# Hybrid attention and RG-LRU layer on eight cores: order of the tile loads, a wait for x tiles 4 to 7, and the last two jobs' transposes between output tiles

## What was changed

- x tiles 0 to 3 are loaded at once; tiles 4 to 7, and all behind them in SP's stream, are issued only when five of the eight ada pieces have been used by TensorE.
- The later x tiles (four for each group, two groups ahead) stand in SP's order at the unit "T" of the group, no longer eight units before its "n".
- The transposes of jobs 38 and 39 leave the loop over the steps and stand on TensorE before output tiles 2 and 4. VectorE's finish of job 39 and the two copies move between the output tiles too, and so do the loads of output tiles 3 to 6 and the stores of the two jobs on SP.
- Output tiles use three pairs of PSUM banks. Bank 7 stays for the transposes. Tile 2 waits for the last sums, and tile i for the eviction of tile i - 3.
- ScalarE starts on the output tiles after the last value matmul, no longer after the last finish.

```diff
--- before.py
+++ after.py
@@ -408,7 +408,7 @@
 
     T_AFTER = {}
     for J in range(NJ):
-        T_AFTER.setdefault(min(job_end(J) - 1 + (16, 16, 16, 20, 26)[J % NJOB], 8 * NST - 1), []).append(J)
+        T_AFTER.setdefault(job_end(J) - 1 + (16, 16, 16, 20, 26)[J % NJOB], []).append(J)
 
 
     V_AFTER = {}
@@ -620,11 +620,15 @@
                 e.dma_start(out=vh[p][:, 16:40, :].rearrange("p a b -> p (a b)"), in_=v_d[h][:, 2080:5200]).then_inc(ld_v2[p], 16)
                 e.dma_start(out=gatt[p].rearrange("p a b -> p (a b)"), in_=g_d[h]).then_inc(ld_g[p], 16)
 
-            for ti in range(8):
+
+            for ti in range(4):
+                tile_load(ti)
+            e.wait_ge(mod_mm, 5)
+            for ti in range(4, 8):
                 tile_load(ti)
             for k in range(3):
                 table(k)
-            for part, j, a in merged(("load", "n", -8), ("table", "p", 1), ("kq", "p", 4), ("t", "t", 3), ("P", "P", 3), ("K", "K", 3),
+            for part, j, a in merged(("load", "T", 0), ("table", "p", 1), ("kq", "p", 4), ("t", "t", 3), ("P", "P", 3), ("K", "K", 3),
                                      ("V", "V", 3), ("G", "G", 4), ("L", "L", 3), ("first", "g", 3), ("heads", "s", 1)):
                 if part == "load":
                     for ti in range(4 * a + 8, min(4 * a + 12, 36)):
@@ -728,6 +732,9 @@
 
             for J in range(NJ):
                 h, jb = divmod(J, NJOB)
+                if J >= NJ - 2:
+                    for i in (3, 4) if J == NJ - 2 else (5, 6):
+                        out_load(i)
                 e.wait_ge(mixo_ok, J + 1)
                 e.dma_start(out=mix_d[h * 128:(h + 1) * 128, jb * 512:(jb + 1) * 512], in_=mixo[J % 2]).then_inc(st_mixo[J % 2], 16)
                 if jb == 4 and h + 2 < 8:
@@ -747,9 +754,11 @@
                     e.wait_ge(st_mixo[1], 16 * (NJ // 2 - 2))
                     for i in range(3):
                         out_load(i)
+            for i in range(7, 12):
+                out_load(i)
             e.wait_ge(st_mixo[0], 16 * NJ // 2)
             e.wait_ge(st_mixo[1], 16 * NJ // 2)
-            for i in range(3, 20):
+            for i in range(12, 20):
                 out_load(i)
             e.wait_ge(st_nst, 16)
             e.wait_ge(st_nk, 16 * 8)
@@ -987,9 +996,9 @@
                     e.wait_ge(av_mm, n - NE + 1)
                 e.activation(out=Et[n % NE][:, :, 0:nq], in_=psum[:, 2 * ss_:2 * ss_ + 2, 0:nq], func=AF.Exp, scale=0.125).then_inc(e_ok, 1)
 
-            e.wait_ge(att_ok, NJ)
+            e.wait_ge(av_mm, 8 * NST)
             for i in range(20):
-                pb = (i % 4) * 2
+                pb = (i % 3) * 2
                 pso = psum[:, pb:pb + 2, :].rearrange("p a b -> p (a b)")
                 e.wait_ge(out_mm, i + 1)
                 v = T.mark(e.activation(out=junk2, in_=pso, func=AF.Square, accum_out=ss_e[:, i:i + 1]))
@@ -1253,7 +1262,7 @@
 
                     if J % NJOB == 4:
                         finish(J - 1)
-                    if J % NJOB != 3:
+                    if J % NJOB != 3 and J < NJ - 1:
                         finish(J)
                 for J in T_AFTER.get(n, []):
                     store(J)
@@ -1264,8 +1273,13 @@
 
             e.wait_ge(gmod_ok, 1)
             for i in range(20):
+                if i == 2:
+                    store(NJ - 2)
+                    finish(NJ - 1)
+                elif i == 4:
+                    store(NJ - 1)
                 j = 0 if i < 16 else 1
-                pb = (i % 4) * 2
+                pb = (i % 3) * 2
                 pso = psum[:, pb:pb + 2, :].rearrange("p a b -> p (a b)")
                 e.wait_ge(out_rt, i + 1)
                 after(e.reciprocal(rs_e[:, i:i + 1], ss_e[:, i:i + 1]))
@@ -1498,14 +1512,18 @@
                     gate_matmul(*G_AFTER[n])
 
             for i in range(20):
-                pb = (i % 4) * 2
+                pb = (i % 3) * 2
+                if i == 2:
+                    transposes(NJ - 2)
+                elif i == 4:
+                    transposes(NJ - 1)
                 e.wait_ge(ld_mt[i % 3], 16 * (i // 3 + 1))
-                if i < 4:
+                if i < 2:
                     e.wait_ge(e_ok, 8 * NST)
-                    if i >= 2:
-                        e.wait_ge(mixo_ok, NJ)
+                elif i == 2:
+                    e.wait_ge(avs_cp, 3 * NJ)
                 else:
-                    e.wait_ge(y_sc, i - 3)
+                    e.wait_ge(y_sc, i - 2)
                 for hc in range(2):
                     for c in range(16):
                         if i == 0 and hc == 0 and c % 4 == 0:
```

## What the kernel has to compute

```python
def sublayer(x, shift, scale, gate, ...):
    h = rms_norm(x, g_pre) * (1.0 + scale) + shift      # shift, scale, gate = silu(cond) @ w_ada + b_ada
    p = h @ w_in
    q, k, v, g_att, x_lru, g_lru = jnp.split(p, SPLITS, axis=-1)
    ...                                                  # rope on q, k; cached k, v ahead of k, v
    o = diff_attention(q, k_all, v_all, lam)             # softmax(q1 k1) v - lam * softmax(q2 k2) v, 8 heads
    att = (rms_norm(o, g_subln) * (1.0 - lam_init)).reshape(B, T, D_ATT) * jax.nn.silu(g_att)
    u = centred_conv(x_lru, conv_w, conv_b)
    ...                                                  # gates, then a forward and a backward scan: hf, hb
    lru = (hf + hb).astype(x.dtype) * jax.nn.silu(g_lru)
    out = jnp.concatenate([att, lru], axis=-1) @ w_out
    x_new = x + gate * rms_norm(out, g_post)
    return x_new, k_flat, v, state
```

## Where the time went without the edit

| | |
|---|---|
| median of 3 runs | 2475.11 us (2472.21 to 2561.36) |
| the profiled execution | 2470.3 us, span of its slowest core (2) 2468.8 us |
| spans of the eight cores | 2449.6 to 2468.8 us |
| busy share of the span | PE 86%, ACT 72%, DVE 45%, POOL 14% |
| first ada matmul, last ada matmul ends, first transposes of x | 17.97, 77.50, 83.76 us |
| ada matmuls: TensorE busy from 15 to 78 us | 37.67 us |
| DMA from 2 to 62 us | 276 GB/s; 16 x tiles, 7 ada pieces and 3 pairs of tables are issued |
| last value matmuls, output tile 0 begins | about 2296 and 2317.0 us |
| 2330 to 2400 us (output tiles) | PE 69.68 of 70 us, granted clock 1.00, DMA share 0.83 |
| 2300 to 2317 us | granted clock 0.50 |

### Its profile

One profiled execution on the slowest core, in us unless ns is written; L12 is line 12 of the kernel. 1 busy time (PEld: TensorE's weight loads), 2 busy tenths in 40 slices (PEclk: granted clock), 3 DMA queues, 4 the chain that ended last, 5 costly groups with the idle time before them and its releaser, 6 DMA issues.

```text
span 2468.8 us, 53954 instructions; the slowest of 8 cores (2449.6 to 2468.8 us)
## 1 busy us (share of the span) xinstructions
PE 2118.0 (86%) x19237; PEld 1262.8 (51%) x19344; DVE 1115.5 (45%) x2408; ACT 1782.6 (72%) x2302; POOL 356.3 (14%) x270
## 2 busy tenths in 40 slices
PE   4758877968787888877999999999999999999697
PEld 0545452625344454535665556556565665666343
DVE  1464757566666677674224223242523333132321
ACT  1344756665757577665999989999999999999211
POOL 0211313122120313130200100000000000000143
PEclk8789998989899999988999999999999999999899
DMA  8654433434242526224602002020201002002285
GB/s 268 142 186 102 122 67 93 86 83 95 77 108 62 121 65 133 72 79 171 156 6 100 21 6 100 4 83 6 83 4 63 26 4 83 6 8 57 64 230 171
DMA packets 180025, 210.73 MB, mean 85 GB/s; under 512 B 77234, under 2 KB 138930, under 8 KB 176564
## 3 DMA queue, kind: packets, MB, share of 16 engines
q1 hardware_dynamic: 129508, 164.24, 21.3%
q0 software_dynamic: 50256, 43.03, 9.5%
HBM read 165.13 MB, written 62.05 MB: 92 GB/s over the span
## 4 chain that ended last, share of the span: by engine, by line
PE 48%; ACT 20%; DVE 15%; issue 11%; DMA 4%; DVEq 1%; POOL 1%; ACTq 0%; SPq 0%; POOLq 0%
PE psum L1466 17%; ACT arena L988 12%; PE psum L1447 10%; PE psum L1281 7%; PE psum L1513 6%; PE psum L1341 3%; DVE arena L1143 2%; ACT arena L971 2%; PE psum L1389 2%; ACT arena L979 1%; ACT arena L964 1%; DVE arena L1166 1%; DMA arena<-w_ada 1%; DMA g_d<-arena 1%; PE psum L1288 1%
## 5 line engine op out<-in xcount | busy, mean ns | idle before, releaser
L988 ACT ACTIVATE arena<-psum 128x1024 bf16<-128x1024 f32 (+1 forms) x1184 | 1088.8, 1065 | 51.5 <-PE psum L1447 49.7
L1466 PE MATMUL psum<-arena 128*128 128x129 bf16 x9344 | 726.9, 222 | 3.4 <-DVE arena L1191 3.4
L1466 PEld LDWEIGHTS psum<-arena 128*128 128x128 bf16 x9344 | 533.4, 98 | 255.1 <-issue 253.1
L1447 PE MATMUL psum<-arena 64*128 64x512 bf16 (+1 forms) x2368 | 462.6, 381 | 39.2 <-ACT arena L988 32.5
L1281 PE MATMUL psum<-arena 128*128 128x512 bf16 x1731 | 424.3, 393 | 41.5 <-ACT arena L931 12.1
L1281 PEld LDWEIGHTS psum<-arena 128*128 128x128 bf16 x1792 | 176.6, 101 | 261.4 <-issue 84.4
L1191 DVE COPY arena<-psum 128x387 f32<-128x387 f32 (+1 forms) x120 | 54.4, 509 | 527.7 <-PE psum L1466 527.7
L1341 PEld LDWEIGHTS psum<-arena 128*128 128x128 bf16 x3840 | 238.7, 102 | 35.4 <-issue 19.3
L1341 PE MATMUL psum<-arena 128*128 128x128 bf16 x3840 | 247.0, 227 | 10.9 <-ACT arena L919 4.2
L1447 PEld LDWEIGHTS psum<-arena 64*128 64x128 bf16 x2368 | 136.1, 93 | 191.7 <-issue 78.1
L815 POOL TENSOR_TENSOR arena<-arena 128x512 bf16<-128x512 f32 x96 | 135.5, 1413 | 422.9 <-DVE arena L1089 381.7
(11 more groups left out here) (131 smaller groups left out, 1946.7 us busy)
## 6 DMA issues: line engine op xcount, KB each, us to landing
arena<-xs SPq DMA_DIRECT2D x48, 512.0 KB, 6.1
arena<-rope_cos SPq DMA_DIRECT2D x64, 256.0 KB, 3.1
arena<-rope_ssin SPq DMA_DIRECT2D x64, 256.0 KB, 3.8
arena<-w_ada POOLq DMA_DIRECT2D x12, 1024.0 KB, 9.7
v_d<-arena SPq DMA_DIRECT2D x80, 130.0 KB, 2.6
kT_d<-arena SPq DMA_DIRECT2D x80, 128.0 KB, 3.0
g_d<-arena SPq DMA_DIRECT2D x40, 256.0 KB, 2.7
mix_d<-arena SPq DMA_DIRECT2D x80, 128.0 KB, 1.9
```

Source lines behind the costliest of these rows:

```text
L988: e.activation(out=Et[n % NE][:, :, 0:nq], in_=psum[:, 2 * ss_:2 * ss_ + 2, 0:nq], func=AF.Exp, scale=0.125).then_inc(e_ok, 1)
L1447: ins = e.matmul(bank(2 * ss_ + m)[:, 0:nq], lhsT=k_tile(n)[m * 64:(m + 1) * 64, :], rhs=q_cols(n)[m * 64:(m + 1) * 64, :], start=True, st ...
L1466: ins = e.matmul(region(r), lhsT=Et[n % NE][:, m, qs * 128:(qs + 1) * 128], rhs=v_tile(n), start=opens(n, r), stop=kt == nkt - 1, skip_gro ...
```

## Expected

The prologue (TensorE needing ada weights) and the seam between attention and output projection were taken to lie on the path that sets the end: 2475 - 20 - 17 - 3 = 2435 us, 8 in 10 within 2416 to 2457.

## On the chip

New time over old: 0.9878, so faster.

The changed kernel takes 2443.32 us (median of 4 runs; 2473.66 us before, beside it). The ratio is 0.9878, with a 95% interval of 0.9849 to 0.9907: 30 us or 1.2% faster. The prediction had 2435 us, from 20 us at the seam, 17 us from the hold in the prologue and 3 us in the staged part. One of the four runs of the changed kernel took 2548.7 us with one die at a lower granted clock; without it the median is 2441.5 us, which is what the totals of the experiments are to be held against. The profiled execution takes 2438.78 us, and its slowest core is core 4.

What follows compares the result with a forecast made beforehand.

Steps and rivals of the forecast that it cites:

- the seam: Between attention and output projection: output tiles 0 and 1 fill TensorE's waits of 10.6 and 8.7 us; 20 us with clock.
- the hold in the prologue: Prologue: holding x tiles 4 and later until five ada pieces are used shortens landings to 3 to 5 us; 17 us off.
- the staged part: Normalisation and projection: x loads placed after the transposes wait for nothing new; little is TensorE's time, so 3 us.
- Three pairs of banks: Output tiles: three pairs in place of four should be enough, as a pair is read within 4 us of its tile's end.
- the slow start: Output projection after the seam: matmuls no longer start on a lowered clock, 1 us of the seam's 20 us.
- Group 1 is wanted only 15 us after group 0: Prologue: x tiles 4 to 7 may arrive later, as group 1 is wanted only some 15 us after group 0.
- The strongest way to slower: Staged part: later loads starve normalisation of x tiles, 9 us lost in each of seven groups, 2501 us; slower given 0.02.

## Review

### Why the prediction was right in its time and wrong in two of its three terms

The main cause of the 30 us: about 22 us come from the seam between attention and the output projection, where TensorE no longer waits for VectorE's last two jobs, and about 10 us from the later place of the x loads in the stream of SP, which no longer stops with stores behind it; the hold of x tiles 4 to 7 gives nothing that can be told. (That the two add up to 32 us is within the spread of the runs.) The time, 2443.3 us, lies in the forecast range of 2416 to 2457 us. That the forecast of 2435 us came within 9 us is in part luck: one term was 17 us too high, another 7 us too low.

**The seam: right.** The prediction read two waits of TensorE for VectorE's last finishes, 10.6 and 8.7 us, and a lowered clock behind them, and counted 20 us. With the new end alone (the last two jobs' transposes, loads and stores between the output tiles) the kernel took 2453.1 us against 2475.5 us. Output tile 0 began 20.5 us behind the last value matmul before (median of the cores), and 0.1 us behind it after. Three pairs of banks were enough: from the first to the last output matmul it took 139.8 us before and 138.9 us after. The granted clock was 0.50, the lower of the two levels (1.2 GHz), from 2300 to 2317 us before, where TensorE had run only a few transposes; the longest output matmul took 631 ns before and 379 ns after. The first eight output matmuls took 3.4 us before and 1.7 us after (core 0), so the slow start cost 1.7 us, where 1 us was forecast. The two sets of transposes that now stand among the output tiles take 0.9 us of it back, which leaves the 0.9 us above.

**The hold in the prologue: the step that failed, 17 us forecast, 0 measured.** The step was to load only x tiles 0 to 3 beside the weights w_ada until TensorE has used five of their eight pieces. It said that landings of ada pieces of 14.3, 9.7 and 6.2 us would shrink by 17 of 30 us, all of it won, and that tiles 4 to 7 would not be missed. The hold alone on the kernel before gave a ratio of 1.0001 (0.9984 to 1.0018), and the changed kernel without the hold took 2442.5 us, against 2443.3 us with it. The sum was too high from the start: a landing is counted from its issue, and TensorE multiplies the piece in the other buffer meanwhile. Before, on the core that these landings were read from (core 2), it stood idle for 11.6, 6.8 and 3.5 us ahead of ada matmuls, 21.9 us against 30.2 us of landings. The landings did shrink, the first two on core 4 from 12.3 and 9.5 to 6.3 and 5.4 us, but the gain went in three places:

- Only 7.7 us were there at the last ada matmul. The held transfers, 2 MB of x, the tables and then more x, were released (at 48.7 us on core 4) with three pieces still to be used. The last two of them landed in 11.8 and 12.7 us, in place of 5.2 and 5.4 us before, and TensorE waited 9.1 us for the pair. The transfers had not become fewer, they had moved.
- About 5 us went to an order that the prediction had not read: VectorE normalises group 1 (tiles 4 to 7) ahead of the modulation. The modulation (scale and shift, made from the ada sums) begins with copies on VectorE that TensorE waits for before it gets to the first transposes. On the slowest core VectorE waited 36.7 us for that group and was done with it at 72.8 us, while the last ada matmul had ended at 69.5 us (36.8 and 74.0 us before, on the same core). With the hold moved behind tile 7 this distance (last ada matmul to first transposes) was 6.8 us, against 10.7 us in the changed kernel and 5.2 us before. "Group 1 is wanted only 15 us after group 0" was true for TensorE and false for VectorE.
- The rest went to the projection weights. The w_att pieces that GpSimd issues had no x tiles beside them before (8.8 us), now moved beside x tiles 6 to 15 and the tables and took 27.1 us, so that the first values came at 88.8 us in place of 83.8 us. With w_att let ahead of x tiles 8 and later the values came 7.1 us behind the first transposes in place of 14.8 us, and the total was no better (2447.2 us): then the x tiles of the following groups were late, 9.3 us of waits. From 52 to 92 us the DMA engines were full after the change. Whether another order of the same bytes gains a little stays open: with tiles 0 to 7 loaded at once and only the rest held, the total was 2438.5 us and the median span of the cores some 4 us shorter than without a hold, in three runs.

**The staged part: right in its direction, too small, 3 us forecast, 10 us measured.** SP issues x loads and stores in one in-order stream, and an x load waits until its slot has been normalised. The prediction saw SP waiting 125.5 us for that with stores behind it, saw engines waiting 32.1 and 23.6 us for such stores, and held that little of it was TensorE's time. With the new end in both kernels, the move of the x loads to the later place alone brought the last transposes of x from 193.4 to 183.4 us and the total from 2453.1 to 2442.5 us. The chain of waits of that stretch (90 to 185 us, core 4), which the prediction didn't ask for, would have said it. Its header for the kernel before, then with the new end and the old place of the loads:

```profile
by line: issue 14.9%; ACT arena L892 12.3%; DVE arena L1061 11.6%; DMA v_d<-arena 10.5%; DMA g_d<-arena 10.0%; DMA kT_d<-arena 8.2%; PE psum L1341 6.9%; DVE arena L1070 2.8%; PE psum L1363 2.4%; DVE arena L1026 2.2%; DVE arena L1028 2.2%; D
```

```profile
by line: issue 14.3%; ACT arena L898 13.7%; DVE arena L1067 11.8%; DMA v_d<-arena 9.0%; DMA g_d<-arena 8.5%; DMA kT_d<-arena 8.3%; PE psum L1352 6.9%; DVE arena L1076 2.8%; DVE arena L1032 2.7%; DVE arena L1034 2.7%; DVE arena L1033 2.7%; P
```

Stores are 28.7% of a 95 us stretch before, 27.3 us, and 25.8% or 24.5 us with the new end; with the new place no store is left among the lines that the header names. One link of it with the old place, in order of time (start us, us, what):

```profile
121.77 2.07 DVE arena L1067 x3
123.90 0.33 SPq L600
124.22 0.06 issue
124.30 0.05 issue
124.35 8.06 DMA g_d<-arena
```

VectorE normalises the tile (L1067), the x load that had waited for it is issued (L600), and only then the g_d store behind it, for which ScalarE waits. Two costs are in this link. One is the stop. The other is that the store, once issued, follows 2 MB of x: 8.1 us for a g_d store. With SP stopping as before, but with the x tiles issued ahead of the stops, a g_d store took 2.3 us, the last transposes came at 187.3 us and the total was 2445.2 us. How the 10 us divide between the two is not shown. By the last transposes (193.4, 187.3, 183.4 us) 6 us went with the x tiles in front of the piled-up stores and 4 us with the stops; by the total (2453.1, 2445.2, 2442.5 us) it is 8 and 3 us; by the start of attention (1152.6, 1150.2, 1143.3 us) it is 2 and 7 us. The reordering also changed the time at which the x tiles moved. And with the new place and no stops a g_d store took 8.0 us again without harm, as the first was issued at 103.8 us in place of 124.3 us. The Trainium skill, "DMA: Bandwidth & Descriptors", section "Queues, rings and completion order", states that each DMA engine consumes the descriptors of one ring in the order of the ring. The traces agree: 8.1 us behind the x tiles and 2.3 us without them, for a store of the same size.

The distance within the part says the same: from the first values to the last transposes it took 106.3 us with the old place and 97.3 us with the new one. In the full change it took 91.9 us: the values began 5 us late there, and most of this was caught up.

**The strongest way to slower** was that later x loads starve the normalisation. It did not come: in the changed kernel ScalarE waited 0.8 us for x from 85 to 190 us on core 4. It is a real danger all the same: when the loads were placed late and SP was made to stop ahead of them as well, ScalarE waited 22.4 us for x, and the kernel took 2466.5 us.

### What to carry to other kernels

In this kernel a wait in an in-order stream of transfers was paid by the stores behind it, and a second time where the piled-up stores followed the loads that had just been let go. Put a load at the point where its slot is free anyway, and read the chain of waits of that stage before calling a queue's waits harmless. Before holding one stream back to speed up another, count what the waiting engine stands idle and not how long a transfer takes from its issue (21.9 against 30.2 us here). Then look at the next stream that will meet the held bytes (w_att, 8.8 us before and 27.1 us after), and at every engine's order for who needs the held data first. Work that needs nothing of the last jobs, such as the first two output tiles here, can fill the wait for them: that gave 22 us.

### What was not expected of the hardware

- Short packets that are cast on the way were dear for the DMA engines. From 52 to 100 us on core 4 of the changed kernel 4.23 MB of q0 (the queue that GpSimd issues to) took 52.8% of the engines' time, and 8.11 MB of q1 (SP's) took 54.2%: 12.5 and 6.7% for each MB. (The shares are sums of the packets' own times and add up to over 100%.) The trace's packets by size say what is dear in q0: those of 8 KB (w_ada, f32 in HBM and in SBUF) took 6.7% for each MB, as much as SP's. Those of 1024, 512 and 256 bytes in SBUF (w_gate; w_att; w_lru and the cache; f32 in HBM, bf16 in SBUF) took 12.4, 16.7 and 21.4%. Counted by the f32 bytes in HBM, twice as many, it is half of that. Whether the cast or the short run is the reason, no run here tells. So a w_att or w_lru piece beside x tiles cost 2.5 to 3.2 times what its size in SBUF says.
- The eight cores differ in the prologue by more than the whole effect of the hold (7.7 us at the last ada matmul): in the changed kernel that matmul came between 60.2 and 70.2 us.
